# A decoder step on one core: attention scores as three products of split operands, with the weights landing in the low part's place

## The edit

The scores of a block become three fp32r products (high queries by high keys, high by low, low by high), each for both heads in their own 64 rows, six matmuls in all. ScalarE makes the high parts and VectorE the low parts: of the keys twice a group (each half of the k chunk copied to both halves of the partitions, which replaces the two copies into `k2`), of the queries in two parts for each q chunk, the low part in place over q. The split keys lie where `raw` is. In the attention layer the weights therefore no longer land in `raw` but in the place of the low part of `wsp`: the load of a quarter waits until TensorE has used that quarter of the chunk before, not until GpSimd has split it. The loads of the next phase into `raw` wait for the samples' scores.

```diff
     xsp = sb("xsp", [P, KT, 2, NT], F32R)
     land = xsp[:, :, :, :].bitcast(F32)
+    z = ExitStack()
+    wland = sb("wland", [P, NQ, 2, QK, P], where=z)[:, :, 1]
+    z.close()
     wsp = sb("wsp", [P, NQ, 2, QK, P], F32R)
+    z = ExitStack()
+    keh = sb("keh", [P, SEQ], F32R, where=z)
+    kel = sb("kel", [P, SEQ], F32R, where=z)
+    z.close()
     raw = sb("raw", [P, NQ, QK, P])
...
     k1 = sb("k1", [P, NT], where=z)
-    k2 = sb("k2", [P, NT], where=z)
     vn = sb("vn", [P, NBLK, 2, 2, HD], F32R, where=z)
+    with ExitStack() as zq:
+        ql = sb("ql", [P, 2, NT], F32R, where=zq)
     q = sb("q", [P, 2, NT], where=z)
+    qh = sb("qh", [P, SEQ], F32R, where=z)
...
-    kst = k2[:, 0:SEQ].rearrange("p (b n) -> p b n", n=P)
+    kst = raw[:, 0:2].rearrange("p a b c -> p (a b) c")
...
-                chunk(w, off, b + c * NQ)
+                for n in range(NQ):
+                    sp.wait_ge(S["w_used"], i * 40 + (c * NQ + n - NQ + Q_B + 1 + CREDIT))
+                    sp.dma_start(wland[:, n, :, :], w[:, n * QK:(n + 1) * QK, bass.ds(off, P)]).then_inc(RAW[n], 16)
...
+        sp.wait_ge(S["smp_pe"], 4 * (B_ITERS - 1) + 2)
         first_chunks(w_ob, W_O2, slice(0, NQ))
...
             for c in chunks:
                 for j in range(NQ):
-                    split(j, i * NBC + c + 1 + loads[j], i * 40 + c * NQ + j - NQ + Q_B, i * 40 + c * NQ + j + 1 + W_O1B,
-                          R_GKV if c < 2 else R_BPRE, j * QK, gained=i * 40 + c * NQ + j + 1)
-
-        with pool.Fori(0, B_ITERS) as i:
+                    n = i * 40 + (c * NQ + j + 1)
+                    hold(pool, RAW[j], (i * NBC + (c + 1 + loads[j])) * 16)
+                    hi, lo, w = wsp[:, j, 0], wsp[:, j, 1], wland[:, j]
+                    for k in range(QK):
+                        row = R_GKV if c < 2 else R_BPRE
+                        op = pool.tensor_scalar(w[:, k], w[:, k], prm[:, j * QK + k, row:row + 1], 1.0, ALU.mult, ALU.mult)
+                    op.then_inc(S["w_gained"], 1)
+                    hold(pool, S["w_gained"], n)
+                    for k in range(QK):
+                        op = pool.tensor_scalar(hi[:, k], w[:, k], 1.0, 1.0, ALU.mult, ALU.mult)
+                    op.then_inc(S["w_hi"], 1)
+                    hold(pool, S["w_hi"], n + W_O1B)
+                    pool.tensor_tensor(lo, w, hi.bitcast(F32), ALU.subtract).then_inc(S["w_split"], 1)
...
             pe.wait_ge(S["s_read"], n + 1)
-            if b == 0:
-                pe.wait_ge(S["psum_read"], i * NBC + Q_CHUNK[j] + C_B + 3)
-            e, lo = j // 2, max(b - 1, 0) * BLK
-            for hf in range(2):
-                keys, r = (k1 if hf == e else k2), slice(hf * HD, hf * HD + HD)
-                op = pe.matmul(ps[:, bank + hf, (BLK if b == 0 else 0):2 * BLK], q[r, j % 2, b * BLK:(b + 1) * BLK],
-                               keys[r, lo:(b + 1) * BLK], start=True, stop=True)
+            if b in (0, 2):
+                pe.wait_ge(S["q_lo"], i * 8 + (j * 2 + b // 2 + 1))
+            if b == 0 and j in (0, 2):
+                pe.wait_ge(S["ke_lo"], i * 2 + (j // 2 + 1))
+            lo = max(b - 1, 0) * BLK
+            cols, keys = slice(b * BLK, (b + 1) * BLK), slice(lo, (b + 1) * BLK)
+            for n, (queries, ke) in enumerate(((qh[:, cols], keh), (qh[:, cols], kel), (ql[:, j % 2, cols], keh))):
+                for hf in range(2):
+                    r = slice(hf * HD, hf * HD + HD)
+                    op = pe.matmul(ps[:, bank + hf, (BLK if b == 0 else 0):2 * BLK], queries[r], ke[r, keys],
+                                   start=(n == 0), stop=(n == 2))
             op.then_inc(S["s_done"], 1)
...
         def keys_values(i):
-            act.wait_ge(S["psum_read"], i * NBC + C_B + 3)
-            act.activation(k2[0:HD, :], k1[HD:P, :], ACT.Copy)
-            act.activation(k2[HD:P, :], k1[0:HD, :], ACT.Copy)
...
+        def key_high(i, e):
+
+            if e == 0:
+                act.wait_ge(S["psum_read"], i * NBC + C_B + 3)
+                act.wait_ge(S["w_split"], W_B + NQ + CREDIT)
+            else:
+                hold(act, S["s_done"], i * 32 + 16)
+            for half in range(2):
+                op = act.activation(keh[half * HD:half * HD + HD, :], k1[e * HD:e * HD + HD, 0:SEQ], ACT.Copy)
+            op.then_inc(S["ke_hi"], 1)
+
+        def query_high(i, j, part):
+
+            lo, hi = ((0, 2 * BLK), (2 * BLK, SEQ))[part]
+            if part == 0:
+                act.wait_ge(S["psum_read"], i * NBC + Q_CHUNK[j] + C_B + 3)
+                hold(act, S["s_done"], i * 32 + j * NBLK)
+            act.activation(qh[:, lo:hi], q[:, j % 2, lo:hi], ACT.Copy).then_inc(S["q_hi"], 1)
...
+        def key_low(i, e):
+
+            dve.wait_ge(S["ke_hi"], i * 2 + (e + 1))
+            rows_e = slice(e * HD, e * HD + HD)
+            for half in range(2):
+                op = dve.tensor_tensor(kel[half * HD:half * HD + HD, :], k1[rows_e, 0:SEQ], keh[rows_e, :].bitcast(F32), ALU.subtract)
+            op.then_inc(S["ke_lo"], 1)
+
+        def query_low(i, j, part):
+
+            lo, hi = ((0, 2 * BLK), (2 * BLK, SEQ))[part]
+            dve.wait_ge(S["q_hi"], i * 8 + (j * 2 + part + 1))
+            dve.tensor_tensor(ql[:, j % 2, lo:hi], q[:, j % 2, lo:hi], qh[:, lo:hi].bitcast(F32), ALU.subtract).then_inc(S["q_lo"], 1)
...
                 op.then_inc(S["smp_q"], 1)
+                query_low(i, j, 0)
...
+            todo += [(10, 0, lambda: key_low(i, 0)), (42, 0, lambda: key_low(i, 1))]
+            todo += [(Q_CHUNK[j] * 8 + 9, 0.5, lambda j=j: query_low(i, j, 1)) for j in range(4)]
```

More of the change, by code:

```diff
@@ L180, in program @@
         "b_in1 v_turned v_hi v_lo kv_ready pt_lo o_low kv_out yb_out0 yb_out1 fin_ready fin_turned fin_sb fin_out0 "
-        "fin_out1 ys_out smp_k_in smp_v_in smp_b_in smp_q smp_pe smp_act smp_dve ones_ready b_used w_hi2 x1_hi x1_lo x1_acc").split()}
+        "fin_out1 ys_out smp_k_in smp_v_in smp_b_in smp_q smp_pe smp_act smp_dve ones_ready b_used w_hi2 x1_hi x1_lo x1_acc ke_hi ke_lo q_hi q_lo").split()}
     LAND = [S[f"land_in{i}"] for i in range(NQ)]
@@ L358, in group @@
         def group(i, first):
-            b = i * 40 + W_B
             for c, (what, j) in enumerate(B_CHUNKS):
@@ L477, in group @@
                 for j in range(NQ):
-                    split(j, i * NBC + c + 1 + loads[j], i * 40 + c * NQ + j - NQ + Q_B, i * 40 + c * NQ + j + 1 + W_O1B,
-                          R_GKV if c < 2 else R_BPRE, j * QK, gained=i * 40 + c * NQ + j + 1)
-        with pool.Fori(0, B_ITERS) as i:
+                    n = i * 40 + (c * NQ + j + 1)
[11 more added lines that the diff above has]
+                    pool.tensor_tensor(lo, w, hi.bitcast(F32), ALU.subtract).then_inc(S["w_split"], 1)
+        for j in range(NQ):
+            split(j, loads[j] + 1, j - NQ + Q_B, j + 1 + W_O1B, R_GKV, j * QK, gained=j + 1)
+        group(0, range(1, NBC))
+        with pool.Fori(1, B_ITERS) as i:
             group(i, range(NBC))
@@ L1170, in attention @@
         def attention(i, last):
-            todo = [(16, 0, lambda: keys_values(i))]
+            todo = [(9, 0, lambda: key_high(i, 0)), (16, 0, lambda: keys_values(i)), (41, 0, lambda: key_high(i, 1))]
+            for j in range(4):
+                for part in range(2):
+                    todo.append((Q_CHUNK[j] * 8 + 8, 0.2 + 0.1 * part, lambda j=j, part=part: query_high(i, j, part)))
             todo += [(72, 0, lambda: sample_keys(i)), (73, 1, lambda: sample_new_key(i)), (75, 1, lambda: sample_turned(i)),
```

## What the kernel has to compute

```python
def sink_attend(q, k, v, dist, valid, sinks, table):
    s = jnp.einsum('...qhgd,...khd->...hgqk', q, k).astype(jnp.float32) * (1.0 / math.sqrt(HEAD_DIM))
    s = s + rel_bias(dist, table)
    s = jnp.where(valid, s, NEG_INF)
    sk = sinks.astype(jnp.float32).reshape(N_KV_HEADS, GROUP, 1, 1)
    m = jnp.maximum(jnp.max(s, axis=-1, keepdims=True), sk)
    p = jnp.exp(s - m)
    p = p / (jnp.sum(p, axis=-1, keepdims=True) + jnp.exp(sk - m))
    o = jnp.einsum('...hgqk,...khd->...qhgd', p, v.astype(jnp.float32))
    return o.astype(q.dtype)
...
    k, v = jnp.split(rmsnorm(x, g_kv) @ w_kv, 2, axis=-1)
...
    xn = rmsnorm(x, g_pre)
    q, gate = jnp.split(xn @ w_qg, 2, axis=-1)
    q = q.reshape(B, T, N_KV_HEADS, GROUP, HEAD_DIM)
    o = banded_attention(q, k, v, sinks, table)   # blocks of 128 queries see 256 keys
    y = o.reshape(B, T, ATT_WIDTH) * jax.nn.silu(gate)
    return x + rmsnorm(y @ w_out, g_post)
```

## The kernel as it stood

| what | value |
|---|---|
| time, median of 3 runs (lowest to highest) | 2874.64 us (2874.26 to 2878.99) |
| span of the profiled execution | 2872.1 us |
| TensorE matmul busy | 2783.6 us (97%) |
| VectorE, ScalarE, GpSimd busy | 1252.0, 797.6, 1417.9 us |
| TensorE's share of the chain that ended last | 88% |
| mean granted TensorE clock | 0.986 |
| GpSimd per quarter in the attention layer: four gains, four high parts, one low part | 382, 299 and 1295 ns each |
| SyncE load of a quarter, issue to landing | 2.8 us |

### Profiler output for the unedited kernel

One profiled execution on the slowest core, in us unless ns is written; L12 is line 12 of the kernel. 1 busy time (PEld: TensorE's weight loads), 2 busy tenths in 40 slices (PEclk: granted clock), 3 DMA queues, 4 the chain that ended last, 5 costly groups with the idle time before them and its releaser, 6 DMA issues.

```text
span 2872.1 us, 51275 instructions
## 1 busy us (share of the span) xinstructions
PE 2783.6 (97%) x17620; PEld 2686.5 (94%) x17620; DVE 1252.0 (44%) x2900; ACT 797.6 (28%) x1856; POOL 1417.9 (49%) x2117
## 2 busy tenths in 40 slices
PE   5999999999999999999999999999999999999997
PEld 5899999999998999998899989998999899899996
DVE  7443454354357101563755175416541655400144
ACT  4133123213304102542422042203320333300343
POOL 1344454354346555566455645554555454455552
PEclk8999999999999999999999999999999999999998
DMA  9321121112124334972111211211121112433686
GB/s 273 94 71 44 62 62 59 43 59 69 41 65 151 112 96 148 291 244 82 38 49 59 62 35 56 60 59 38 45 67 58 38 45 79 152 96 99 191 256 212
DMA packets 386764, 277.35 MB, mean 97 GB/s; under 512 B 16504, under 2 KB 363961, under 8 KB 385465
## 3 DMA queue, kind: packets, MB, share of 16 engines
q1 hardware_dynamic: 310602, 187.84, 21.8%
q10 hardware_dynamic: 75976, 87.19, 9.2%
HBM read 217.19 MB, written 62.10 MB: 97 GB/s over the span
## 4 chain that ended last, share of the span: by engine, by line
PE 88%; DVE 7%; DMA 2%; issue 1%; ACT 1%; POOL 0%; SPq 0%; DVEq 0%; ACTq 0%; POOLq 0%
PE ps L547 54%; PE ps L644 21%; PE ps L586 3%; PE ps L714 2%; PE ps L740 2%; PE ps L727 2%; PE ps L630 2%; DVE xsp L1294 1%; DVE xsp L1358 1%; DVE xsp L1290 1%; DMA raw<-in_a_w_out 1%; ACT pt L1122 1%; DMA out_y_prompt<-stg 1%; DVE q L1589 0%; PE ps L520 0%
## 5 line engine op out<-in xcount | busy, mean ns | idle before, releaser
L547 PE MATMUL ps<-xsp,wsp 128*128 128x344 f32 (+2 forms) x10080 | 1643.3, 322 | 4.5 <-POOL wsp L441 4.5
L547 PEld LDWEIGHTS ps<-xsp,wsp 128*128 128x128 f32 x10080 | 1587.0, 188 | 44.5 <-issue 37.8
L644 PE MATMUL ps<-xsp,wsp 128*128 128x320 f32 (+1 forms) x4032 | 647.7, 322 | 3.1 <-POOL wsp L467 3.1
L644 PEld LDWEIGHTS ps<-xsp,wsp 128*128 128x128 f32 x4032 | 641.0, 188 | 5.2 <-POOL wsp L467 3.1
L429 POOL CAST wsp<-raw 128x512 fp32r<-128x512 f32 x272 | 224.2, 824 | 683.8 <-PE ps L547 366.2
L434 POOL TENSOR_SCALAR raw<-raw,prm 128x128 f32<-128x128 f32 x640 | 234.0, 382 | 487.6 <-PE ps L547 473.0
L431 POOL TENSOR_TENSOR wsp<-raw,wsp 128x512 fp32r<-128x512 f32 x272 | 408.3, 1501 | 50.5 <-POOL wsp L429 50.5
L1454 DVE TENSOR_TENSOR acc<-acc,stg 128x640 f32<-128x640 f32 (+1 forms) x64 | 72.7, 1137 | 515.6 <-ACT stg L1004 258.5
L467 POOL TENSOR_TENSOR wsp<-raw,wsp 128x512 fp32r<-128x512 f32 x128 | 172.0, 1355 | 130.4 <-ACT wsp L973 129.9
L441 POOL TENSOR_TENSOR wsp<-raw,wsp 128x512 fp32r<-128x512 f32 x160 | 207.3, 1295 | 29.3 <-POOL wsp L438 29.3
L438 POOL TENSOR_SCALAR wsp<-raw 128x128 fp32r<-128x128 f32 x640 | 174.6, 299 | 31.2 <-POOL raw L434 31.2
(11 more groups left out here) (203 smaller groups left out, 2425.5 us busy)
## 6 DMA issues: line engine op xcount, KB each, us to landing
raw<-in_a_w_in SPq DMA_DIRECT2D x128, 256.0 KB, 2.8
raw<-in_a_w_out SPq DMA_DIRECT2D x128, 256.0 KB, 2.8
raw<-in_b_w_qg SPq DMA_DIRECT2D x128, 256.0 KB, 2.8
raw<-in_b_w_out SPq DMA_DIRECT2D x128, 256.0 KB, 2.8
o_t<-stg ACTq DMA_DIRECT2D x32, 320.0 KB, 2.2
xsp<-o_t ACTq DMA_DIRECT2D x16, 640.0 KB, 5.1
xsp<-x_t ACTq DMA_DIRECT2D x16, 640.0 KB, 6.8
xr<-in_x_prompt SPq DMA_DIRECT2D x8, 1024.0 KB, 8.4
```

The costliest lines, as they stand in the source:

```text
L547: return pe.matmul(ps[:, b0 + g, 0:w], wsp[:, slots[j], wh, k, :], xsp[:, kk, xh, at:at + w], start=(j == 0 and k == 0 and n == 0), stop=( ...
L644: op = pe.matmul(ps[:, b0 + g, 0:w], wsp[:, j, wh, k, :], xsp[:, j * QK + k, xh, at:at + w], start=(j == 0 and k == 0 and n == 0), stop=(j ...
```

## On the chip

The kernel now needs 0.6% more time.

The changed kernel takes 2894.07 us (median of 4 runs, 2892.54 to 2895.17) against 2874.45 us for the kernel before, measured beside it: a ratio of 1.006, 95% interval [1.0047, 1.0072]. It is slower by about 20 us. The profiled execution has a span of 2890.6 us, 18.5 us more than before.

The account below looks back on a forecast made before the run. The prediction took TensorE, busy for 97% of the span, to bound the attention layer. Scores save 36 us, waits cost 4 us, so 32 us saved: 2842 us, 8 times in 10 between 2810 and 2874.

Parts of the forecast that it names:

- the saving, put at 36 us: Attention scores on TensorE: a full block takes 0.47 us, 0.16 us less; 224 full blocks give 36 us.
- the waits, put at 4 us: Losses in the attention layer and next phase: 3 us for preparing q, 1 us for the next phase's first load.
- TensorE bounds the layer: Attention layer: TensorE is busy for 97% of the span; other engines' work counts only where it makes TensorE wait.
- the first scores of a pair: Copy and subtraction of q fit barely into the 1.4 us before these scores; 3 us lost behind an earlier softmax.
- The 16 first blocks of a pair, which were to give nothing: Score blocks with half the keys, 0.42 us each, counted as 32 in the forecast: no saving.
- The bound by weight loads: Score block on TensorE: six weight loads at 75 ns, 0.45 us, bound it, not the 0.36 us of streaming.
- The two halves of 64 rows run side by side: Score matmuls: both heads' halves already overlap, so three fp32r pairs need about 0.36 us of streaming.
- the rival built on the contrary: Score halves do not overlap: six matmuls take 0.72 us, kernel near 2900 us; slower in any way had 0.11.
- The new landing of the weights is hidden: Attention weights: a quarter lands in 2.8 us, takes GpSimd 4.0 us, against some 17 us until needed.
- The next phase's loads behind the samples' scores cost 1 us: End of the attention layer: the next phase's first load, held back by the samples' scores, costs 1 us.

## Afterwards

### Why the prediction was wrong

The forecast was 2842 us, 32 us saved; the kernel takes 2894 us, 20 us more than before. The cause, outright: the scores do get faster on TensorE, but by 6.3 us in all, and the change hands their preparation to VectorE, which makes it ahead of outputs that TensorE waits for (15.4 us), and holds SyncE's queue behind the samples' scores (6.6 us); the gemm's matmuls, the layer's large products, took 6.5 us more besides, at the lower clock. Two steps failed: the saving, put at 36 us, which is 30 of the 52 us between forecast and result, and the waits, put at 4 us, which turned what was left of the gain into a loss.

- **TensorE bounds the layer, so VectorE's work counts only where it makes TensorE wait.** Right as a principle, but I priced that wait at 3 us by looking at one place only, the first scores of a pair. There it was indeed small (the wait for the low queries was 1.7 us). The waits came elsewhere, before the products with v: four times, 2.54 us of subtractions for the second half of the keys stood ahead of an attention output in VectorE's order. With those subtractions two slots later and nothing else changed, the kernel took 2885.8 us, 8.3 us less. In a variant that also kept the next phase's loads from waiting for the samples' scores, outputs put ahead of the queries' preparation took off another 4.3 us (2877.6 to 2873.4 us). VectorE idle for more than half of the span says nothing about this; what counts is what stands behind a new instruction in its order.
- **The saving on the scores, 0.16 us a block for 224 full blocks, 36 us.** Wrong twice, in the count and in the price. There are 112 full blocks, since the layer runs four groups and not eight: the count of matmuls by form was there to be read. And a full block fell by 0.07 to 0.09 us, not by 0.16: 0.63 to 0.55 us (median) from its first matmul to the gemm, 0.84 to 0.75 us from the last transpose. The 16 first blocks of a pair, which were to give nothing, went from 0.42 to 0.48 us. The bound by weight loads, 75 ns each for six of them, was not the right one. A pair of matmuls costs 0.12 us, its streaming (without one of the three pairs, the score gaps of 128 blocks fell by 16.1 us, where two weight loads a block would have made 19 us), and what remains is the price of going to 64-row matmuls and back. The trace of the change shows it at four places: the first 64-row weight load starts 0.2 us after the last transpose, where transposes follow each other by 0.11 us; the first pair starts 0.22 us ahead of the second, where the next are 0.12 us apart; the gemm starts 0.21 us after the last pair, not 0.12 us; and the gemm's second matmul comes 0.25 us after the first, where 0.146 us is usual for 320 columns. With four 128-row matmuls in place of the six of 64 rows, these stretches are shorter by 0.20 us (the first two together), 0.09 us and 0.10 us, and the median from the last transpose to the gemm is 0.59 us. The kernel before has the first and the last of these delays as well, so the change saves none of this price. The Trainium skill, "TensorEngine Tiling (Array Packing)", section "Key Properties", says that changing the tiling mode drains TensorE; the trace fits it, at about 0.1 us at each of these four places.
- **The two halves of 64 rows run side by side.** Right, and the rival built on the contrary (that the kernel would end near 2900 us for lack of it) falls, though its time was the closer one, by luck. With both heads read from the same 64 rows the kernel took 2933.3 us, 39 us more, and the gaps of the scores grew by 45 us. The Trainium skill's "TensorEngine Tiling (Array Packing)", section "Key Properties", says that different tiles can load weights and multiply in parallel; the trace agrees, the two matmuls of a pair start 3 ns apart here (median).
- **The new landing of the weights is hidden.** Nearly right. The kernel before with the landing alone took 2878.5 us, a ratio of 1.0013 [1.0004, 1.0022], and TensorE's two waits at the turns of the group loop were 5.2 us instead of 4.5 us. Up to 4.5 us may belong to the landing; over the attention layer its trace is 2.4 us longer, of which matmuls at the lower clock make up 2.5 us and the other differences cancel.
- **The next phase's loads behind the samples' scores cost 1 us.** Wrong by 6 us, since I priced only the weights. SyncE's queue is in order: the four landings of activations stood behind the same wait, and the first matmul of the output phase came 8.2 us after the one before it instead of 1.6 us. With the samples' keys in another buffer and the loads waiting for the last prompt scores only (and the keys' subtractions later), the gap was back and the kernel took 2877.6 us. With only two of the four landings issued ahead of the wait, that gap fell to 2.1 us, but the next one grew from 4.6 to 6.8 us and the kernel was only 1.3 us faster: the weights still came late, and beside GpSimd's work on them VectorE's four subtractions for the first quarter of the activations took 7.2 us instead of 4.6 us.
- **The clock was not priced.** In the change, the stretches at 1.2 GHz between 1240 and 2500 us sum to 41.0 us, against 13.7 us before. A gemm matmul of 392 columns takes 0.33 us in them, not 0.18 us, one of 320 columns 0.27 us, not 0.15 us; 75 of them fell there in the change and 24 in the kernel before, between the first k chunk and the output phase. Three of the stretches (3.4 us each) begin 0.6 to 1.4 us after the end of one of the four 2.2 us waits before a product with v, and 17 us of them begin in the 8.2 us gap at the output phase or within 8 us behind it. The remaining 13.7 us stand at the two turns of the group loop, where TensorE idles 2.3 to 2.4 us; the kernel before has 6.8 us there. With the keys' subtractions later, the four waits and the three stretches behind them were gone, but another one, the 13.7 us at the turns of the loop and 20.5 us at the output phase make 37.5 us. Between gemm matmuls, the four kernels with those waits (the change and three variants of it) spent 3.5 to 6.5 us more than the kernel before, four without them (one of these the landing alone) 1.0 to 2.5 us more. So the waits seem to bring a part of the 6.5 us; how much is not settled.

### What to carry to other kernels

Before an engine with idle time is given new work, look in its instruction order for what the bound engine needs from behind the new instruction, at every place where it is put, and not only at its own consumer; the same for a wait put into a DMA queue, where everything behind it waits too. Count instructions by form in the trace before multiplying a saving by a number from the program. In this kernel, small matmuls between large ones paid for a change of tile shape on either side: with both halves of a split operand stacked in the rows, all 128 rows at once with one product more were faster (2864.1 us) than pairs of 64 rows (2873.4 us in the best order tried) and than full fp32 (2875 us).

### What the runs showed that was not expected

- Going from 128-row to 64-row matmuls and back costs about 0.4 us a block in all, more than the three pairs' streaming (0.35 us). With the high and low queries stacked in 128 rows, 12.5 us came back at the gemm's second matmul alone (128 times 0.25 us became 0.15 us); the gaps between gemm matmuls summed to 11.2 us less than in the kernel before, which had never been counted as part of the scores.
- Four 128-row fp32r matmuls of 256 columns, weights and all, take 0.55 us to the gemm, where two 64-row fp32 matmuls side by side took 0.63 us.
- The 2.54 us of subtractions for the second half of the keys, on an engine that is busy 45% of the time, cost TensorE 2.06 us in each of the four groups, nearly their full length, because the output behind them was needed by a product already in order.
- VectorE's subtraction of 128 x 1024 elements took 1.22 us while GpSimd was idle and 1.6 to 2.3 us beside most GpSimd instructions, in the kernel before as in the change.
